# Output products of two state quarters joined, and u's first group evicted tile by tile, in a hybrid decoder step

## The diff under test

Three edits. Of u's first group, the last two k tiles are multiplied output tile by output tile, each tile is signalled when it is full, and VectorE evicts the four tiles apart, two of them between the steps of `turn_h0(0)`. In each state half, the products of quarters 0 and 1 are made one directly behind the other; the two k tiles that stood between them are made ahead of quarter 0. The last q group is squared in two parts, and `head_means` waits for each part.

```diff
@@ scalar
-            nc.scalar.activation(au3, q3[:, 4:8, :], ACT.Square).then_inc(squared, 1)
+            for at in (0, 2):
+                nc.scalar.activation(au3[:, at:at + 2, :], q3[:, 4 + at:6 + at, :], ACT.Square).then_inc(squared, 1)
@@ vector
+            def u0_out(o):
+
+                u = UNIT["g_u0"]
+                dve.wait_ge(u_tile_full, o + 1) if o < 3 else unit_full(dve, u)
+                tt(u3[:, o, :], banks(u)[:, o, :], r_b[:, :], ALU.mult).then_inc(evacuated[u % 2], 1)
+
             def turn_h0(half):
...
+                if half == 0:
+                    u0_out(0)
                 linked()
                 link(tt(later[:, 0, :, :], parts[0][:, 0, :, :], parts[1][:, 1, :, :], ALU.add))
                 link(tt(later[:, 1, :, :], parts[0][:, 1, :, :], parts[1][:, 0, :, :], ALU.subtract))
+                if half == 0:
+                    u0_out(1)
                 linked()
...
             turn_h0(0)
-            u = UNIT["g_u0"]
-            unit_full(dve, u)
-            for o in range(4):
-                tt(u3[:, o, :], banks(u)[:, o, :], r_b[:, :], ALU.mult).then_inc(evacuated[u % 2], 1)
+            u0_out(2)
+            u0_out(3)
@@ tensor
-            def head_means(name, squares, n):
+            def head_means(name, squares, n, ready=None):
                 u = UNIT[name]
                 unit_free(pe, u)
                 for k in range(n):
+                    if ready:
+                        ready(k)
                     done = mm(banks(u)[:, k, :], head_mean, squares[:, k, :])
                 return done
...
-            gemm_full("g_u0", S_U0, GROUP_STEPS, xg3, tiles_ready(x_gained), range(12, KT))
+            gemm_full("g_u0", S_U0, GROUP_STEPS, xg3, tiles_ready(x_gained), range(12, 14))
+
+
+            u, n = UNIT["g_u0"], S_U1 - 1
+            pe.wait_ge(raw_loaded[n % SLOTS], (n // SLOTS + 1) * 16)
+            pe.wait_ge(x_gained, KT)
+            for o in range(OUTS):
+                for kk in range(STEP_K):
+                    done = mm(banks(u)[:, o, :], raw4[:, n % SLOTS, kk, o * P:(o + 1) * P], xg3[:, KT - 2 + kk, :],
+                              start=False, stop=kk == STEP_K - 1)
+                done.then_inc(u_tile_full if o < OUTS - 1 else step_used, 1)
...
-            gemm_full("g_kv", S_KV, GROUP_STEPS, xg3, part=range(12))
+            gemm_full("g_kv", S_KV, GROUP_STEPS, xg3, part=range(14))
             project_states(0, 0)
-            gemm_full("g_kv", S_KV, GROUP_STEPS, xg3, part=range(12, 14))
             project_states(0, 1)
             gemm_full("g_kv", S_KV, GROUP_STEPS, xg3, part=range(14, KT))
             project_states(0, 2)
...
             gemm_full("g_q1", S_Q1, GROUP_STEPS, xg3, part=range(6, 11))
+            gemm_full("g_q1", S_Q1, GROUP_STEPS, xg3, part=range(11, 13))
             project_states(1, 0)
-            gemm_full("g_q1", S_Q1, GROUP_STEPS, xg3, part=range(11, 13))
             project_states(1, 1)
             gemm_full("g_q1", S_Q1, GROUP_STEPS, xg3, part=range(13, KT))
...
-            pe.wait_ge(squared, 3)
-            head_means("qn1", au3, 4).then_inc(psum_full, 1)
+            head_means("qn1", au3, 4, tiles_ready(squared, before=2, per=2)).then_inc(psum_full, 1)
```

More of the change, by code:

```diff
@@ L287, in build_program @@
         x_squared = sem("x_squared")
+        u_tile_full = sem("u_tile_full")
         x_summed = sem("x_summed")
```

## What the kernel has to compute

```python
z = rmsnorm(x, attn_norm_g) @ w_in           # 2048 -> q (1024), k (256), v (256), u (1024)
bu = einsum('ntgh,gph->ntgp', u, B_bar)      # complex, 64 groups of 64 states
h = associative_scan(ssm_combine, (A_bar, bu + A_bar*h0 at token 0))
y = real(einsum('ntgp,ghp->ntgh', h, C)) + D_skip * u
q = rmsnorm(q, q_norm_g)                     # per head
...
y = hidden + square(relu(rmsnorm(hidden) @ w_mlp_up)) @ w_mlp_down
```

## Where the time went without the edit

| what | value |
|---|---|
| time, median of 3 runs | 1182.05 us (1180.84 to 1182.28) |
| profiled execution: time, span | 1180.99 us, 1179.2 us |
| TensorE (PE) busy | 1172.9 us, 99% |
| weight loads (PEld) busy | 1103.8 us, 94% |
| VectorE (DVE) busy | 750.6 us, 64% |
| ScalarE (ACT) busy | 426.1 us, 36% |
| GpSimd (POOL) busy | 137.2 us, 12% |
| granted TensorE clock | 1.0 |
| chain of waits, by engine | PE 94%, DVE 4%, issue 1%, ACT 1% |

### Its profile

The page is one execution under the profiler, slowest core; times in us unless marked ns, Lnnn a source line. Parts: engine busy times, 40 slices in busy tenths (PEclk is TensorE's granted clock), DMA queues, the critical chain, the costliest instruction groups (busy, mean ns, idle before and its releaser), DMA issues.

```text
span 1179.2 us, 20257 instructions
## 1 busy us (share of the span) xinstructions
PE 1172.9 (99%) x8494; PEld 1103.8 (94%) x8494; DVE 750.6 (64%) x759; ACT 426.1 (36%) x515; POOL 137.2 (12%) x83
## 2 busy tenths in 40 slices
PE   9999999999999999999999999999999999999998
PEld 7677576799999999999999999999999999999998
DVE  7899899899776565554455555445554545565454
ACT  6110012975544333333333433333433333433331
POOL 0411603000000000100000100000100000110000
PEclk9999999999999999999999999999999999999999
DMA  7543334424455454454454455445445554445553
GB/s 291 166 129 109 122 115 155 164 93 161 145 181 182 163 170 161 163 177 162 163 173 165 144 186 171 162 163 171 149 161 187 171 161 164 158 153 185 171 171 117
DMA packets 55192, 190.29 MB, mean 161 GB/s; under 512 B 7864, under 2 KB 10168, under 8 KB 54712
## 3 DMA queue, kind: packets, MB, share of 16 engines
q1 hardware_dynamic: 54824, 188.79, 48.2%
q10 hardware_dynamic: 288, 0.30, 0.1%
HBM read 185.82 MB, written 5.28 MB: 162 GB/s over the span
## 4 chain that ended last, share of the span: by engine, by line
PE 94%; DVE 4%; issue 1%; ACT 1%; POOL 0%; POOLq 0%
PE psum L1370 94%; DVE states L745 1%; DVE turn L745 1%; DVE states L934 1%; DVE out_turn L745 0%; DVE out_turn L976 0%; PE psum L1489 0%; ACT gate L606 0%; DVE q_t L994 0%; ACT L531 0%; DVE q_t L745 0%; ACT au L554 0%; DVE carry_p L745 0%; DVE kv_t L1028 0%; ACT sq L516 0%
## 5 line engine op out<-in xcount | busy, mean ns | idle before, releaser
L736 DVE TENSOR_TENSOR w_lo<-w_raw,w_hi 128x1024 fp32r<-128x1024 f32 x292 | 407.3, 1407 | 385.3 <-ACT w_hi L450 384.5
L1370 PE MATMUL psum<-mov_b,w_hi 128*128 128x288 f32 x2624 | 522.4, 295 | 0.3 <-ACT gate L606 0.3
L450 ACT ACTIVATE w_hi<-w_raw 128x1024 fp32r<-128x1024 f32 x292 | 306.5, 1058 | 480.8 <-PE psum L1370 480.3
L1370 PEld LDWEIGHTS psum<-mov_b,w_hi 128*128 128x128 f32 x2624 | 419.8, 188 | 1.6 <-issue 0.7
L1370 PE MATMUL psum<-mov_a,w_hi 128*128 128x288 f32 x2048 | 406.6, 295 | 0.0
L1370 PE MATMUL psum<-mov_b,w_lo 128*128 128x288 f32 x1312 | 385.4, 294 | 0.0
L1370 PEld LDWEIGHTS psum<-mov_a,w_hi 128*128 128x128 f32 x2048 | 327.7, 188 | 0.1
L1370 PE MATMUL psum<-mov_a,w_lo 128*128 128x288 f32 x1024 | 300.7, 294 | 0.0
L1370 PEld LDWEIGHTS psum<-mov_b,w_lo 128*128 128x128 f32 x1312 | 247.6, 189 | 0.0
L1370 PEld LDWEIGHTS psum<-mov_a,w_lo 128*128 128x128 f32 x1024 | 193.3, 189 | 0.0
L1370 PE MATMUL psum<-x_g,w_raw 128*128 128x288 f32 x640 | 162.4, 411 | 0.0
(11 more groups left out here) (182 smaller groups left out, 518.9 us busy)
## 6 DMA issues: line engine op xcount, KB each, us to landing
w_raw<-in_w SPq DMA_DIRECT2D x335, 512.0 KB, 3.3
h_t<-in_x SPq DMA_DIRECT2D x3, 576.0 KB, 8.7
out_y<-h_t SPq DMA_DIRECT2D x3, 576.0 KB
b_w<-in_b SPq DMA_DIRECT2D x1, 1024.0 KB, 7.6
c_w<-in_c SPq DMA_DIRECT2D x1, 1024.0 KB, 7.5
k_cache<-in_kc SPq DMA_DIRECT2D x1, 1024.0 KB, 5.7
v_cache<-in_vc SPq DMA_DIRECT2D x1, 1024.0 KB, 7.3
out_kc<-in_kc SPq DMA_DIRECT2D x1, 992.0 KB
```

Source lines behind the costliest of these rows:

```text
L450: nc.scalar.activation(hi3[:, n % SLOTS, :], raw3[:, n % SLOTS, :], ACT.Copy) \
L736: nc.vector.tensor_tensor(lo3[:, n % SLOTS, :], raw3[:, n % SLOTS, :], hi3[:, n % SLOTS, :].bitcast(F32), ALU.subtract) \
L1370: return nc.tensor.matmul(out, lhs_t, rhs, start=start, stop=stop)
```

## Expected

TensorE, busy 99% of the span, was taken to bound the kernel. The first half's 1.9 us, u's 0.6 gain included, plus net 0 in the second, added to 1182.05 gave 1184.0 us, range 1182.5 to 1185.3.

## Timing with the edit

About level: a run takes 0.27% more time than it did.

The changed kernel takes 1184.69 us (median of 14 runs, 1182.87 to 1186.49) against 1181.15 us for the kernel before, run beside it (14 runs, 1180.45 to 1182.34). The ratio is 1.0027, 95% interval 1.002 to 1.0034: about 3.2 us slower (the two medians lie 3.5 us apart).

What follows compares the result with a forecast made beforehand.

Steps and rivals of the forecast that it cites:

- u's evictions tile by tile gain 0.6 us: u's first group: TensorE's 0.60 us idle before the first state projection goes, as VectorE evicts finished tiles early; gain 0.6 us.
- The join in the first half makes TensorE wait: First state half: quarter 0's products come at 107.6, VectorE's two turns end at 120.4, TensorE waits 2.7 us before quarter 3.
- The half ends 1.9 us later, with the next group at 122.5: End of the first state half: next group at 122.5 instead of 120.59, 1.9 us later, the 0.6 gain included.
- quarter 3 takes 1.95: First state half, after TensorE's wait: quarter 3's products take 1.95 us before the next group starts.
- The joins save some 0.3 us of changes of work: First state half: joining the products of quarters 0 and 1 saves only some 0.3 us.
- The second half comes out at zero: Second state half: later products delay the next turn by 0.5 us, the split squaring gives it back before the means; net 0.
- the forecast of 1.9: Whole kernel: 1.9 us slower, from the first half's later end, with the second half at net 0.

## Looking back

### Why the prediction was right on the whole, and which of its terms were off

The change makes the kernel about 3.2 us slower (ratio 1.0027, 1.002 to 1.0034), and the main cause is the join in the first state half. The two k tiles that stood between the out products of quarters 0 and 1 now stand ahead of both, so quarter 0's products come 3.2 us later by the clock of the trace. VectorE turns quarter 2 into the buffer that these products still read, so it idles 4.25 us; its turns of quarters 2 and 3 end at 120.17, and TensorE waits 2.50 us ahead of quarter 3's products. With only these two k tiles put back the kernel took 1181.05 us, ratio 0.9999 (0.999 to 1.0008); with this join as the only change it took 1185.13 us, 1.0035 (1.0022 to 1.0049); with the joins kept and a third buffer for quarter 2 it took 1180.65 us, 0.9999 (0.999 to 1.0008).

The prediction was 1184.0 us, slower; the median is 1184.69. Its mechanism is the one that the runs show, but that the number came so close is in part luck. It added 1.9 us to 1182.05, the median of three runs; over 14 runs the kernel before has 1181.15, and from there the forecast would have been 1183.05. It also held a change within 0.2% to be the likeliest (chance 0.58, against 0.35 for slower by more), and a slowdown of 0.27% came.

Point by point:

- **u's evictions tile by tile gain 0.6 us.** Right in mechanism, too small. The first state projection has no idle time ahead of it any more. The stretch from the end of u's first group to the last of the states' inputs took 33.65 us in the kernel before and takes 32.66, a gain of 0.99: 0.67 up to the first state projection, and 0.32 at the next pairs' input matmuls (a row of 2.07 us for one of 2.39). In the four other profiled kernels with this edit it takes 32.65 to 32.78. The end of that stage shows only 0.67 of it (62.66 for 63.33), because the changed kernel's execution was 0.32 late before it reached the edit.
- **The join in the first half makes TensorE wait.** Right in mechanism and close in size: a wait of 2.7 us was predicted, 2.50 was measured; VectorE's turns were to end at 120.4 and ended at 120.17.
- **The half ends 1.9 us later, with the next group at 122.5.** The forecast's own terms, turns that end at 120.4 and 1.95 for quarter 3, add up to 122.35, which is 1.8 late. The next group came at 123.86, 3.27 us late, because the step "quarter 3 takes 1.95" took the full clock for granted. At the end of the wait the granted clock fell to 0.50 (1.2 GHz), and the products took 3.64 us; with the wait filled by idle matmuls they took 2.08 at a clock of 1.00, so the half clock cost 1.56 us in that execution. It does not come in every one: with the first half's join alone, the profiled execution had the same 2.50 us of waiting and a full clock. Without the half clock the first half would end 3.27 - 1.56 = 1.71 us late, 0.32 of it from ahead of the edits. The Trainium skill, page "TensorE: Matmul & The Clock Gate", section "HAM oscillation — how this bites in real kernels", says of a kernel with short bursts of matmuls that its waits for transfers between them put TensorE back to half clock, and that half of the time spent so is lost. The trace agrees in the loss, 1.56 us on 3.64, a little under half; the wait here was for VectorE, and of two executions with it one kept the full clock.
- **The joins save some 0.3 us of changes of work.** About 0.15 in the first half: from the end of the states' inputs the changed kernel's TensorE needs 44.81 us to quarter 0's products and 10.25 from there to quarter 3's, less the wait, against 40.94 and 14.27 before. Quarter 3 itself, at the full clock, takes 2.08 behind a wait and 2.05 without one, so 0.12 remain.
- **The second half comes out at zero, because squaring the last q group in two parts gives back the 0.5 us by which the join delays VectorE.** The delay was right (0.49 us of idle time ahead of quarter 2's turn), and at the head means most of it is given back: behind the first half they are only 0.10 us later than before. But the gate's first matmul does not follow the head means; it follows ScalarE's chain of squares, copy, table load and logarithm, and two half squares take 1.26 us where one took 1.16. The half lost 0.52 us. With both joins undone and the split kept, the head means come 0.38 us earlier than before and the gate no earlier: its stretch takes 88.99 us, against 89.50 with the second join and 89.00 in the kernel before.

The sum of the profiled execution: 0.32 (late ahead of the edits) - 0.99 (u) - 0.12 (joins) + 2.50 (wait) + 1.56 (half clock) + 0.52 (second half) = 3.79 us, where the spans differ by 3.8.

Without the late start and the half clock these terms give 1.91 us. Of the changed kernel's 14 runs three have a mean granted clock of 1.000, and their spans are 1181.1 to 1181.3 us, 2.0 above the 1179.2 of the kernel before; the other eleven have 0.997 to 0.999 and spans of 1182.6 to 1184.7. So the forecast of 1.9 agrees with what the change costs where the clock does not fall, but there too errors cancel: u gained more, the joins saved less, and the second half lost what was to come out at zero.

How often the clock falls at the wait is not settled by single traces. That the ratio gives 3.2 us and the profiled execution 3.8 fits two things, neither of them shown run by run: not all runs lose the half clock, and the kernel before also loses something at another place in some runs (of 27 of its runs 5 have spans of 1180.2 to 1181.1 us, the others 1178.7 to 1179.8).

### What to carry to other kernels

Before work is moved ahead of an operation, look at what that operation releases on the other engines: here the products of one quarter freed the buffer that the next turn but one needed, and the two k tiles between them had been covering that turn. Where the order is wanted all the same, a buffer removes the dependency. With a third buffer and the joins kept, the loss was gone (1180.65 us). A new wait of TensorE should be priced with what the clock may do behind it, 1.56 us on a wait of 2.50 in one execution here and nothing in another, and an early operand helps only if the consumer that ends last is the one it feeds: the earlier squares brought the head means forward and not the gate.

### What was not expected of the hardware

The granted clock fell in a wait of 2.50 us in one execution and did not in another with the same wait. It also fell without any wait. In the kernel whose wait was filled with idle matmuls, behind 2.8 us of the sample attention's small matmuls (most of 16 columns), with PE shown as busy throughout, the windows have 0.50 from 263 to 266 us, and the matmuls' rows there lengthen from 0.43 to 0.68 us for two. All these kernels have this place, and a fall there fits the two groups of runs of one kernel, some 1.5 us apart (spans of 1181.0 to 1181.7 and 1182.6 to 1183.0 us with the wait filled); only the profiled executions show it directly. The Trainium skill, page "TensorE: Matmul & The Clock Gate", section "What's actually happening", says that the clock has two states, half and full, and that the moment at which it rises varies from run to run. The trace shows these two levels only, with values between them in stretches that hold a change.
